# Two orders of work in a hybrid encoder layer: how products of a seven-product scheme alternate, and in which steps of a head no projection stands

## The chip, the cores and the metric

One core of a Trainium2 chip runs the whole program. The metric is device time in microseconds (us), the median of the runs: 1865.62 us for the kernel before, from three runs between 1865.60 and 1866.13 us. The engines are TensorE (PE, matrix products), VectorE (DVE), ScalarE (ACT), GpSimd (POOL) and the queue of SyncE (SP), which issues the transfers. Each takes its instructions strictly in program order and waits on semaphores.

## The reference

One layer, 512 tokens of width 2048. The stages that the change touches are the combined input projection and, per head (8 of them), the gated linear recurrence and the neighbourhood attention.

```python
h = _rms(x, norm_g[i])
u = h @ w_in[i]
(hq, hi, hf_fwd, hf_bwd, hgate, nq, nk, nv, ngate, m_a, m_b) = jnp.split(u, _SPLITS, axis=-1)
oa = _hgrn2_bidir(hq, hi, hf_fwd, hf_bwd, lower[i, 0], lower[i, 1])   # two scans, 128 x 128 state
oa = _rms(oa, hgrn_onorm[i]).reshape(B, S, HG_W).astype(x.dtype)
ya = (oa * jax.nn.silu(hgate)) @ w_branch_a[i]
q = _rms(nq.reshape(B, S, NA_HEADS, NA_HD), na_qnorm[i])
k = _rms(nk.reshape(B, S, NA_HEADS, NA_HD), na_knorm[i])
ob = _neighbourhood_attention(q, k, v, na_rpb[i])
yb = (ob * jax.nn.silu(ngate)) @ w_branch_b[i]
y = jax.nn.sigmoid(m_a) * ya + jax.nn.sigmoid(m_b) * yb
x = x + y @ w_out[i]
g = jax.nn.sigmoid(_rms(x, ple_norm[i]) @ w_ple_gate[i])
x = x + (p[i] @ w_ple[i]) * g
```

## The kernel before

Every large product is made of three passes: each float32 operand is split into a high part (ACT copies it, rounded) and a low part (DVE subtracts), and PE adds high x high, low x high and high x low. A block of weights is therefore loaded by SP, then split by ACT, then by DVE, then used by PE, in rings of three slots. PE is kept busy from end to end; what is written around it is the order in which the other engines feed it.

The program has these stages in order: normalising and turning x; gate columns by a seven-product (Strassen-like) scheme; two **row groups**, which compute the value columns of the two branches; eight **heads**; the merge; the output projection and the last gated addition.

**Row groups.** A group (`g`) has 28 rows `j`: seven products `u` of four chunks `kp` each. A row is 12 matmuls of 512 columns. The order is `row_unit(j)`. Products 0, 1 and 6 take their weights as loaded. Products 2, 3, 5 and 4 take a difference of weight blocks, which DVE forms in place in `r_in` (`row_sum`, L1381) from a block that an earlier product used. ACT's split of such a row (`row_hi`, L432) waits for that sum (semaphore `r_sum`, numbered by `ROW_SUMS`); of any other row, for its load. DVE's own split is `row_lo` (L438). Both splits wait until PE has finished the row three places back (`p_unit`). On DVE a step `j` of the group is: split row `j`, then perhaps an eviction of two finished PSUM banks (`row_evict`, L1396 to L1420), then the sum of row `j + 2` if it has one. Products 2 and 3 alternate in pairs of chunks (rows 8 to 15: 2 2 3 3 2 2 3 3), then 6 and 5 (rows 16 to 23), so that two rows lie between the use of a block and the use of the sum formed on top of it. Of the four slots of `r_in` that loads pass through, each is refilled by `row_fetch` when the row four places back in the stream of loads has given it up.

**Heads.** A head has 14 projection units (7 tiles of 128 columns, two units of 24 matmuls each) and 18 steps. `STEP_UNIT` says in which step a unit stands: PE computes that unit at the start of the step, and ACT and DVE split the unit two places ahead of it (`split_hi` L334, `split_lo` L343). Each engine's loop over the steps then adds the work of the recurrence of head `h` and, in steps 0 to 7, the attention of head `h - 1` (`late`). Before, steps 7, 10, 14 and 16 have no unit. What matters here of PE's steps: step 6 ends with the last value product of the attention of the head before (L2004), which waits for ACT's copy of the transposed probabilities (`prob_t`, L1102). Step 8 begins the recurrence with `intra(h, 0)` (L1928). Step 11 has `intra(h, 1)` (L1938 first), which waits for `q_side`, four query products of the backward direction on DVE (L1487). Step 13 has `updates(h, 1)` and `mean_square(h, 0)` (L1950, L1971, L1972). Step 15 has `mean_square(h, 1)`, which waits for `sq_lo_done` (DVE L1548, behind ACT's L1057, L1075 and L1060, which wait for `mean_square(h, 0)`), and `outputs(h)` (L1966), which waits for `state_ready` (DVE L1539 and L1543, which wait for `updates(h, 1)`). Step 17 has `mean_square(h, 2)`.

Of the kernel before, what the change touches and what calls it, by code (L numbers as in the profile page):

```python
# [49 lines left out]
def build_kernel(nc, x, p, norm_g, w_in, hgrn_lb, hgrn_onorm, na_qnorm, na_knorm, na_rpb,  # L50
# [20 lines left out]
    TILES = [HQ, HF, HB, HG, NQ, NK, NG]  # L71
    TA = {j: n + 1 for n, j in enumerate(TILES)}
    NJ, NU = len(TILES), 2 * len(TILES)
    STEPS = 18
    STEP_UNIT = {i: n for n, i in enumerate(i for i in range(STEPS) if i not in (7, 10, 14, 16))}
    U_MERGE = H * NU
    U_BRANCH = U_MERGE + 8
    U_OUT = U_BRANCH + 2 * KT
# [29 lines left out]
    with ExitStack() as ctx:  # L108
# [5 lines left out]
        def sem(name):  # L114
            return ctx.enter_context(nc.semaphore(name))
# [124 lines left out]
        qhi_done, qlo_done, p_unit, p_sum, p_evict = (sem(n) for n in ("qhi_done", "qlo_done", "p_unit", "p_sum", "p_evict"))  # L240
# [5 lines left out]
        r_sum, r_p1, r_evict = (sem(n) for n in ("r_sum", "r_p1", "r_evict"))  # L246
# [80 lines left out]
        def split_hi(act, us, i, width=1024):  # L327
            s = us.slot(i)
            act.wait_ge(raw_ready[s], us.fills(i) * 16)
            if not us.reuses(i):  # L330
                act.wait_ge(p_unit, P_ALL - 4)
            else:
                act.wait_ge(unit_done, us.num(i) - (RING - 1))
            nc.scalar.activation(w_hi[:, s, 0:width], w_raw[:, s, 0:width], ACT.Copy).then_inc(hi_done, 1)  # L334

        def split_lo(dve, us, i, width=1024):
            s = us.slot(i)
            dve.wait_ge(hi_done, us.num(i) + 1)
            if not us.reuses(i):
                dve.wait_ge(p_unit, P_ALL - 4)  # L340
            else:
                dve.wait_ge(unit_done, us.num(i) - (RING - 1))
            nc.vector.tensor_tensor(w_lo[:, s, 0:width], w_raw[:, s, 0:width],  # L343
                                    w_hi[:, s, 0:width].bitcast(F32), ALU.subtract).then_inc(lo_done, 1)
# [18 lines left out]
        def p_num(r, b, u):  # L363
            return r * 21 + (PLAIN + 7 * b + u)
# [14 lines left out]
        def row_unit(j):  # L379

            if j < 8:
                return (0, 1)[j % 2], j // 2
            if j < 24:
                return ((2, 3), (6, 5))[j // 8 - 1][j // 2 % 2], j % 2 + j % 8 // 4 * 2
            return 4, j - 24

        ROW_SIDE = [(0, 0), (0, 1), 1, 2, (1, 1), 3, 4]
        ROW_PAIR = {0: 0, 1: 1, 2: 2, 3: 3, 5: 0, 6: 1, 4: 3}
        ROW_AT = {row_unit(j): j for j in range(28)}
        ROW_SUMS = {**{8 + n: n + 1 for n in range(8)}, **{(18, 19, 22, 23)[n]: 9 + n for n in range(4)}, **{24 + n: 13 + n for n in range(4)}}  # L390

        def row_bank(u, t):
            n = 2 * ROW_PAIR[u] + t
# [2 lines left out]
        def row_chain(kp):  # L396
            return (2, 3, 0, 1)[kp]

        def row_stream(j):

            return j // 2 if j < 8 else j - 4 if j < 24 else (22, 23, 20, 21)[j - 24]

        STREAM_UNIT = {row_stream(j): j for j in range(28) if row_unit(j)[0]}

        def row_load(g, j):

            u, kp = row_unit(j)
            kh, nh = {0: (0, 0), 1: (1, 0), 2: (0, 1), 3: (1, 1), 6: (1, 1), 5: (0, 1), 4: (1, 0)}[u]
            if u == 0:
                return row_chain(kp), g + 1, kh, nh, kp  # L410
            n = row_stream(j)
            return 4 + n % 4, g * 6 + n // 4 + 1, kh, nh, kp

        def row_slot(j):

            u, kp = row_unit(j)
            if u in (0, 2, 3, 4):
                return row_chain(kp)
            return row_load(0, j - 2 if u == 5 else j)[0]

        def row_ready(eng, g, j):
            slot, n = row_load(g, j)[:2]
            eng.wait_ge(r_ready[slot], 16 * n)

        def row_hi(act, g, j):
            num = P_ROWS + 28 * g + j
            if j in ROW_SUMS:
                act.wait_ge(r_sum, 16 * g + ROW_SUMS[j])
            else:
                row_ready(act, g, j)  # L430
            act.wait_ge(p_unit, num - 2)
            nc.scalar.activation(q_hi[:, num % RING, :], r_in[:, row_slot(j), :], ACT.Copy).then_inc(qhi_done, 1)  # L432

        def row_lo(dve, g, j):
            num = P_ROWS + 28 * g + j
            dve.wait_ge(qhi_done, num + 1)
            dve.wait_ge(p_unit, num - 2)
            nc.vector.tensor_tensor(q_lo[:, num % RING, :], r_in[:, row_slot(j), :],  # L438
                                    q_hi[:, num % RING, :].bitcast(F32), ALU.subtract).then_inc(qlo_done, 1)
# [74 lines left out]
        def branch_of(i):  # L514

            return (i % 2, i // 2) if i < 4 else (i // 2, i % 2)
# [24 lines left out]
        def _(sp):  # L541
# [46 lines left out]
            def row_fetch(g, j):  # L588

                slot, n, kh, nh, kp = row_load(g, j)  # L590
                first = P_ROWS + 28 * g
                if g == 0 and j in (0, 2, 4, 6):
                    sp.wait_ge(qlo_done, p_num(0, len(BLOCKS) - (2 if kp < 2 else 1), (5, 6)[kp % 2]) + 1)
                elif g == 0 and j in (1, 3):
                    sp.wait_ge(qlo_done, p_num(0, len(BLOCKS) - 1, 4) + 1)
                elif g == 0 and j in (5, 7):
                    sp.wait_ge(c_stored[kp - 2], 16 * LOOPS)
                elif j in (0, 2, 4, 6):
                    sp.wait_ge(qlo_done, first - 4 + kp + 1)
                else:  # L600
                    n = row_stream(j) - 4
                    o = STREAM_UNIT[n % 24]
                    base, sums = (first, 16 * g) if n >= 0 else (first - 28, 16 * g - 16)
                    if o < 8:
                        sp.wait_ge(qlo_done, base + o + 1)
                    elif row_unit(o)[0] == 6:
                        sp.wait_ge(qlo_done, base + o + 3)
                    else:
                        sp.wait_ge(r_sum, sums + ROW_SUMS[o])
                c = COL[(HI, NV)[g]] + 512 * nh  # L610
                dst = r_in[:, slot, :].rearrange("p (k n) -> p k n", k=2)
                k0 = 8 * kh + 2 * kp
                sp.dma_start(dst, win_v[:, k0:k0 + 2, c:c + 512]).then_inc(r_ready[slot], 16)
# [78 lines left out]
            for i in range(2 * KT):  # L692
                n, b = branch_of(i)
# [211 lines left out]
        def _(act):  # L905
# [198 lines left out]
            def head(h):  # L1104
                us = Units(NU * h)
                for i in range(STEPS):
                    if i in STEP_UNIT:
                        split_hi(act, us, STEP_UNIT[i] + AHEAD)
                    if h > 0:
# [145 lines left out]
        def _(dve):  # L1255
# [115 lines left out]
            def row_sum(g, j):  # L1371

                u, kp = row_unit(j)
                row_ready(dve, g, j)
                if u in (3, 4):
                    dve.wait_ge(r_sum, 16 * g + ROW_SUMS[ROW_AT[(2 if u == 3 else 3, kp)]])
                if u == 5:
                    o, x, y = row_slot(j), row_slot(j), row_load(g, j)[0]
                else:
                    o, x, y = row_slot(j), row_load(g, j)[0], row_slot(j)  # L1380
                TT(r_in[:, o, :], r_in[:, x, :], r_in[:, y, :], ALU.subtract).then_inc(r_sum, 1)  # L1381
# [40 lines left out]
            for g in range(GROUPS):  # L1422
                for j in range(28):
                    row_lo(dve, g, j)
                    if g == 0 and j in (1, 2):
                        evict(LOOPS - 1, 2, j + 4)
                    if g and j == 2:
                        row_evict(g - 1, 6)
                    for n, at in enumerate((11, 18, 19, 25, 26, 27)):
                        if j == at:  # L1430
                            row_evict(g, n)
                    if j + 2 in ROW_SUMS:
                        row_sum(g, j + 2)
            split_lo(dve, Units(0), 0)
            row_evict(GROUPS - 1, 6)
            split_lo(dve, Units(0), 1)
# [166 lines left out]
            def head(h):  # L1603
                us = Units(NU * h)
                for i in range(STEPS):
                    if i in STEP_UNIT:
                        split_lo(dve, us, STEP_UNIT[i] + AHEAD)
                    if h > 0:
# [182 lines left out]
        def _(pe):  # L1791
# [216 lines left out]
            def head(h):  # L2008
                us = Units(NU * h)
                for i in range(STEPS):  # L2010
                    if i in STEP_UNIT:
                        u = STEP_UNIT[i]
                        n = NJ * h + u // 2
# [179 lines left out]
```

## Time and profile before

| | us |
|---|---|
| median of the runs | 1865.62 |
| the profiled execution, its own time | 1865.62 |
| its span, first to last instruction | 1863.9 |
| TensorE matmul busy | 1803.9 (97%) |
| VectorE busy | 1193.5 (64%) |
| ScalarE busy | 835.3 (45%) |
| GpSimd busy | 197.1 (11%) |
| mean granted TensorE clock | 0.985 of full |

The page's busy time of PE counts each matmul with its drain, so back-to-back matmuls overlap and the distance between their starts says how fast PE goes. "Idle before" is the time an engine stood still ahead of an instruction, with the instruction elsewhere that ended the wait. The row groups lie at 317 to 469 us of the span, the heads from 471 us, one every 99 us.

### The profile page before, as it was taken

Reading aid. Unit: us, or ns where it says so; the run is one execution under the profiler, and the core shown is the slowest. Engines: PE = TensorE matmul, PEld = TensorE weight load, DVE = VectorE, ACT = ScalarE, POOL = GpSimd, SP = SyncE. Lnnn points to the kernel's source line nnn. Section 1 sums busy time; section 2 is a strip of 40 time slices with the busy share of each in tenths; the row PEclk is TensorE's granted clock in tenths of the full one; section 3 lists DMA queues with packets and bytes.
Section 4 is the critical chain, followed back from the end, with each engine's and each line's share of the span. In section 5 each row is a group of like instructions: output and inputs, shape, how many; then the busy total and the mean of one; then the engine's idle time right before and its main releaser. Section 6 shows DMA issues by size and latency. Waiting matters only on the chain.

```text
span 1863.9 us, 24074 instructions
## 1 busy us (share of the span) xinstructions
PE 1803.9 (97%) x9337; PEld 1551.5 (83%) x9337; DVE 1193.5 (64%) x1408; ACT 835.3 (45%) x1133; POOL 197.1 (11%) x205
## 2 busy tenths in 40 slices
PE   6999999999999999999999999999999999999998
PEld 5899999888778787878787887878888888888887
DVE  6977776788577778686877767776444432244332
ACT  7444444443556556474747464645322232234221
POOL 4000000000130304040302112220000000000000
PEclk9999999999999999999999999999999999999999
DMA  7343444675523232323233231324545535565332
GB/s 227 92 122 114 149 132 141 198 259 163 161 71 108 84 97 88 102 85 89 82 99 91 74 112 55 110 78 153 174 137 152 157 131 163 167 240 180 127 131 75
DMA packets 287661, 240.89 MB, mean 129 GB/s; under 512 B 9657, under 2 KB 233944, under 8 KB 286032
## 3 DMA queue, kind: packets, MB, share of 16 engines
q1 hardware_dynamic: 284096, 227.59, 39.8%
q0 software_dynamic: 3472, 12.05, 1.8%
q8 instruction: 60, 0.98, 0.2%
q14 instruction: 33, 0.27, 0.0%
HBM read 210.80 MB, written 28.80 MB: 129 GB/s over the span
## 4 chain that ended last, share of the span: by engine, by line
PE 76%; DVE 12%; ACT 7%; issue 3%; DMA 1%; SPq 0%; ACTq 0%; DVEq 0%
PE mm_ps L1869 8%; PE mm_ps L1871 8%; PE mm_ps L1870 8%; PE mm_ps L2094 5%; PE mm_ps L2095 5%; PE mm_ps L2093 5%; DVE dif L1476 3%; PE ax_ps L1938 2%; PE ax_ps L1856 2%; PE ax_ps L1858 2%; PE ax_ps L1857 2%; PE ax_ps L1871 2%; PE ax_ps L1870 2%; PE ax_ps L1869 2%; PE ax_ps L2095 2%
## 5 line engine op out<-in xcount | busy, mean ns | idle before, releaser
L343 DVE TENSOR_TENSOR w_lo<-w_raw,w_hi 128x1024 fp32r<-128x1024 f32 (+1 forms) x200 | 271.6, 1365 | 382.5 <-ACT w_hi L334 382.3
L334 ACT ACTIVATE w_hi<-w_raw 128x1024 fp32r<-128x1024 f32 (+1 forms) x200 | 226.8, 1138 | 427.4 <-PE ax_ps L2095 208.5
L1869 PE MATMUL mm_ps<-act_hl,w_hi 128*128 128x512 f32 x960 | 384.6, 401 | 1.3 <-DVE w_lo L343 1.3
L1871 PE MATMUL mm_ps<-act_hl,w_lo 128*128 128x512 f32 x960 | 374.7, 390 | 0.0
L1870 PE MATMUL mm_ps<-act_hl,w_hi 128*128 128x512 f32 x960 | 374.3, 390 | 0.0
L1871 PEld LDWEIGHTS mm_ps<-act_hl,w_lo 128*128 128x128 f32 x960 | 180.1, 188 | 38.9
L1869 PEld LDWEIGHTS mm_ps<-act_hl,w_hi 128*128 128x128 f32 x960 | 180.6, 188 | 36.8 <-issue 1.7
L1870 PEld LDWEIGHTS mm_ps<-act_hl,w_hi 128*128 128x128 f32 x960 | 180.6, 188 | 35.3
L962 ACT ACTIVATE q_hi<-q_raw 128x1024 fp32r<-128x1024 f32 x84 | 87.6, 1057 | 141.7 <-DVE q_raw L1319 81.2
L2093 PE MATMUL mm_ps<-w_hi,act_hl 128*128 128x512 f32 x384 | 149.9, 390 | 0.0
L2095 PE MATMUL mm_ps<-w_lo,act_hl 128*128 128x512 f32 x384 | 149.4, 389 | 0.0
L2094 PE MATMUL mm_ps<-w_hi,act_hl 128*128 128x512 f32 x384 | 149.4, 389 | 0.0
L1310 DVE TENSOR_TENSOR q_lo<-q_raw,q_hi 128x1024 fp32r<-128x1024 f32 x84 | 101.8, 1223 | 52.7 <-ACT q_hi L962 52.2
L829 POOL TENSOR_TENSOR key<-key,low_h 128x512 f32<-128x512 f32 x16 | 19.0, 1187 | 874.1 <-ACT key L1069 874.1
L432 ACT ACTIVATE q_hi<-r_in 128x1024 fp32r<-128x1024 f32 x56 | 59.5, 1062 | 90.8 <-PE ax_ps L1910 47.7
L1476 DVE TENSOR_TENSOR dif<-cum 128x512 f32<-128x512 f32 x96 | 90.5, 956 | 0.5
L438 DVE TENSOR_TENSOR q_lo<-r_in,q_hi 128x1024 fp32r<-128x1024 f32 x56 | 68.5, 1222 | 28.1 <-ACT q_hi L432 27.9
L2095 PEld LDWEIGHTS mm_ps<-w_lo,act_hl 128*128 128x128 f32 x384 | 72.1, 188 | 14.9
L2093 PEld LDWEIGHTS mm_ps<-w_hi,act_hl 128*128 128x128 f32 x384 | 72.1, 188 | 14.9
L2094 PEld LDWEIGHTS mm_ps<-w_hi,act_hl 128*128 128x128 f32 x384 | 72.1, 188 | 14.8
L1856 PE MATMUL ax_ps<-s_hl,q_hi 128*128 128x256 f32 x288 | 81.6, 283 | 1.8 <-DVE q_lo L1310 1.8
L1857 PE MATMUL ax_ps<-s_hl,q_hi 128*128 128x256 f32 x288 | 81.5, 283 | 0.0
(299 smaller groups left out, 3818.5 us busy)
## 6 DMA issues: line engine op xcount, KB each, us to landing
w_raw<-in_w_in SPq DMA_DIRECT2D x120, 512.0 KB, 3.8
q_raw<-in_w_in SPq DMA_DIRECT2D x56, 512.0 KB, 5.8
r_in<-in_w_in SPq DMA_DIRECT2D x56, 512.0 KB, 4.7
w_raw<-in_w_ple_gate SPq DMA_DIRECT2D x20, 768.0 KB, 4.4
w_raw<-in_w_out SPq DMA_DIRECT2D x16, 768.0 KB, 4.3
w_raw<-in_w_branch_a SPq DMA_DIRECT2D x16, 512.0 KB, 3.7
w_raw<-in_w_branch_b SPq DMA_DIRECT2D x16, 512.0 KB, 3.7
g_ab<-gate_dram SPq DMA_DIRECT2D x14, 512.0 KB, 4.2
```

What stands on the lines that cost most here:

```text
L334: nc.scalar.activation(w_hi[:, s, 0:width], w_raw[:, s, 0:width], ACT.Copy).then_inc(hi_done, 1)
L343: nc.vector.tensor_tensor(w_lo[:, s, 0:width], w_raw[:, s, 0:width], w_hi[:, s, 0:width].bitcast(F32), ALU.subtract).then_inc(lo_done, 1)
L1310: TT(q_lo[:, s, :], quarter(b, P_QUARTER[u]), q_hi[:, s, :].bitcast(F32), ALU.subtract).then_inc(qlo_done, 1)
L1476: TT(dif[:, n % 2, :].rearrange("p (b w) -> p b w", w=w), v, ref, ALU.subtract).then_inc(dif_ready, 1)
L1856: MM(bank, wh, m[:, 0], start=k == 0, stop=False)
L1857: MM(bank, wh, m[:, 1], start=False, stop=False)
L1869: MM(bank, wh, m_hi[:, k0 + k, :], start=start and k == 0, stop=False)
L1870: MM(bank, wh, m_lo[:, k0 + k, :], start=False, stop=False)
L1871: mm = MM(bank, wl, m_hi[:, k0 + k, :], start=False, stop=stop and k == kn - 1)
L2093: MM(o, a_h, wh, start=start, stop=False)
L2094: MM(o, a_l, wh, start=False, stop=False)
L2095: mm = MM(o, a_h, wl, start=False, stop=stop)
```

## The change

There are two edits. In the heads, the unit of a tile now stands in the two steps that carry the tile's own number, so that steps 6, 7, 14 and 15 have no unit (before: 7, 10, 14, 16). In the row groups, products 2 and 3 alternate chunk by chunk (2 3 2 3 ...), and so do 6 and 5; DVE forms the sum of row `j + 1` instead of row `j + 2` at step `j`; product 4's loads are taken in the order of its rows. The semaphore counts of the loads follow from that.

```diff
-    STEP_UNIT = {i: n for n, i in enumerate(i for i in range(STEPS) if i not in (7, 10, 14, 16))}
+    STEP_UNIT = {i: 2 * TILES.index(i // 2) + i % 2 for i in range(STEPS) if i // 2 in TILES}
...
             if j < 8:
                 return (0, 1)[j % 2], j // 2
+            if j < 16:
+                return (2, 3)[j % 2], (j - 8) // 2
             if j < 24:
-                return ((2, 3), (6, 5))[j // 8 - 1][j // 2 % 2], j % 2 + j % 8 // 4 * 2
+                return (6, 5)[j % 2], (j - 16) // 2
             return 4, j - 24
...
-        ROW_SUMS = {**{8 + n: n + 1 for n in range(8)}, **{(18, 19, 22, 23)[n]: 9 + n for n in range(4)}, **{24 + n: 13 + n for n in range(4)}}
+        ROW_SUMS = {**{8 + n: n + 1 for n in range(8)}, **{17 + 2 * n: 9 + n for n in range(4)}, **{24 + n: 13 + n for n in range(4)}}
...
-            return j // 2 if j < 8 else j - 4 if j < 24 else (22, 23, 20, 21)[j - 24]
...
+            return {1: 0, 3: 1, 5: 2, 7: 3}[j] if j < 8 else j - 4
...
-            return row_load(0, j - 2 if u == 5 else j)[0]
+            return row_load(0, j - 1 if u == 5 else j)[0]
...
+                elif j in (1, 3, 5, 7):
+                    sp.wait_ge(r_sum, 16 * (g - 1) + ROW_SUMS[24 + kp])
+                elif j in (8, 9, 10, 11):
+                    sp.wait_ge(qlo_done, first + 2 * (j - 8) + 2)
+                elif j < 20:
+                    sp.wait_ge(r_sum, 16 * g + ROW_SUMS[j - 4])
+                elif j % 2 == 0:
+                    sp.wait_ge(qlo_done, first + j - 4 + 2)
                 else:
...
+                    sp.wait_ge(r_sum, 16 * g + ROW_SUMS[j - 4])
...
-                    if j + 2 in ROW_SUMS:
-                        row_sum(g, j + 2)
+                    if j + 1 in ROW_SUMS:
+                        row_sum(g, j + 1)
```

DVE in the second row group, rows 17 to 21, before. L438 splits a row's weights, L1381 forms a sum, L1399 and L1402 evict; the first row here is the split of row 17.

```order
L438 TENSOR_TENSOR q_lo<-r_in,q_hi 128x1024
L1381 TENSOR_TENSOR r_in<-r_in 128x1024
L438 TENSOR_TENSOR q_lo<-r_in,q_hi 128x1024
L1399 TENSOR_TENSOR r_u<-ax_ps,r_u 128x512 x2
L438 TENSOR_TENSOR q_lo<-r_in,q_hi 128x1024
L1402 TENSOR_TENSOR r_u<-ax_ps,r_u 128x512 x2
L438 TENSOR_TENSOR q_lo<-r_in,q_hi 128x1024
L1381 TENSOR_TENSOR r_in<-r_in 128x1024
L438 TENSOR_TENSOR q_lo<-r_in,q_hi 128x1024
```

The same stretch after the change, where every line number is one lower (L437 splits, L1380 sums); the first row here is the splits of rows 17 and 18.

```order
L437 TENSOR_TENSOR q_lo<-r_in,q_hi 128x1024 x2
L1398 TENSOR_TENSOR r_u<-ax_ps,r_u 128x512 x2
L1380 TENSOR_TENSOR r_in<-r_in 128x1024
L437 TENSOR_TENSOR q_lo<-r_in,q_hi 128x1024
L1401 TENSOR_TENSOR r_u<-ax_ps,r_u 128x512 x2
L437 TENSOR_TENSOR q_lo<-r_in,q_hi 128x1024
L1380 TENSOR_TENSOR r_in<-r_in 128x1024
L437 TENSOR_TENSOR q_lo<-r_in,q_hi 128x1024 x2
```

The sum that row 19 needs stood ahead of the split of row 18 and now stands behind it and behind an eviction, directly ahead of the split of row 19; row 21's sum likewise stands directly ahead of its split.

PE in a head, steps 13 to 16, before: the last rows of the 12th unit, `updates(h, 1)` (L1950), `mean_square(h, 0)` (L1971, L1972) and the first rows of the 13th unit.

```order
L1869 MATMUL mm_ps<-act_hl,w_hi 128x512
L1870 MATMUL mm_ps<-act_hl,w_hi 128x512
L1871 MATMUL mm_ps<-act_hl,w_lo 128x512
L1950 MATMUL ax_ps<-val,st_kt 128x128 x3
L1971 MATMUL ax_ps<-squares,mean_w 128x512
L1972 MATMUL ax_ps<-squares,mean_w 128x512
L1869 MATMUL mm_ps<-act_hl,w_hi 128x512
```

The same place after the change, `outputs(h)` (L1965) only begun.

```order
L1870 MATMUL mm_ps<-act_hl,w_lo 128x512
L1949 MATMUL ax_ps<-val,st_kt 128x128 x3
L1970 MATMUL ax_ps<-squares,mean_w 128x512
L1971 MATMUL ax_ps<-squares,mean_w 128x512
L1970 MATMUL ax_ps<-squares,mean_w 128x512
L1971 MATMUL ax_ps<-squares,mean_w 128x512
L1965 MATMUL ax_ps<-base_k,val 128x128
```

The 13th unit is gone from between the first and the second mean square: it now comes behind `outputs(h)`.

PE in steps 5 and 6 of heads 1 to 7, before: the transposed probabilities (L1994) and the value products (L2004) of the head before.

```order
L1871 MATMUL mm_ps<-act_hl,w_lo 128x512
L1994 MATMUL ax_ps<-ident,prob 128x128 x2
L2004 MATMUL ax_ps<-prob_t,n_v 128x128 x2
L1869 MATMUL mm_ps<-act_hl,w_hi 128x512
L1870 MATMUL mm_ps<-act_hl,w_hi 128x512
```

The same steps after the change (L1993 and L2003).

```order
L1870 MATMUL mm_ps<-act_hl,w_lo 128x512
L1993 MATMUL ax_ps<-ident,prob 128x128 x2
L2003 MATMUL ax_ps<-prob_t,n_v 128x128 x4
L1868 MATMUL mm_ps<-act_hl,w_hi 128x512
L1869 MATMUL mm_ps<-act_hl,w_hi 128x512
```

The last two value products stood behind the 7th unit and now follow the two before them at once.

## Rows read from the trace of the kernel before

**Rows 1.** The page: span, and TensorE's busy time, share and instructions.
```profile
span 1863.9 us, 24074 instructions
PE 1803.9 (97%) x9337; PEld 1551.5 (83%) x9337; DVE 1193.5 (64%) x1408; ACT 835.3 (45%) x1133; POOL 197.1 (11%) x205
```

**Rows 2.** Waits, whole span: line waited for; us in total, times, longest.
```profile
PE ax_ps L1938 <- DVE lev_q L1487: 33.7, 8, 4.3
...
PE mm_ps L1869 <- DVE w_lo L343: 1.3, 1, 1.3
```

**Rows 3.** Timeline, PE, first and last matmul of the row groups: start, length.
```profile
316.89 0.40 PE L1908 MATMUL mm_ps<-q_hi,act_hl 128*128 128x512 f32 x1
...
469.15 0.39 PE L1910 MATMUL ax_ps<-q_lo,act_hl 128*128 128x512 f32 x1
```

**Rows 4.** Timeline, DVE, second row group, in brackets the idle time before.
```profile
440.67 1.23 DVE L438 TENSOR_TENSOR q_lo<-r_in,q_hi 128x1024 fp32r<-128x1024 f32 x1 [0.29 <-ACT q_hi L432]
...
457.68 1.22 DVE L1381 TENSOR_TENSOR r_in<-r_in 128x1024 f32<-128x1024 f32 x1
458.81 1.22 DVE L438 TENSOR_TENSOR q_lo<-r_in,q_hi 128x1024 fp32r<-128x1024 f32 x1
459.95 0.68 DVE L1408 TENSOR_TENSOR r_c<-mm_ps,r_u 128x512 f32<-128x512 f32 x1
...
461.14 1.21 DVE L1381 TENSOR_TENSOR r_in<-r_in 128x1024 f32<-128x1024 f32 x1
```

**Rows 5.** Timeline, ACT, second row group.
```profile
439.58 1.06 ACT L432 ACTIVATE q_hi<-r_in 128x1024 fp32r<-128x1024 f32 x1 [1.66 <-PE ax_ps L1910]
...
458.93 1.06 ACT L432 ACTIVATE q_hi<-r_in 128x1024 fp32r<-128x1024 f32 x1 [1.21 <-DVE r_in L1381]
```

**Rows 6.** The page, DMA issues: KB each, median us to landing.
```profile
r_in<-in_w_in SPq DMA_DIRECT2D x56, 512.0 KB, 4.7
```

**Rows 7.** Timeline, PE, sixth head (index 5): its small products between units.
```profile
998.22 0.48 PE L1869 MATMUL mm_ps<-act_hl,w_hi 128*128 128x512 f32 x1
...
1026.95 3.78 PE L1938 MATMUL ax_ps<-lev_q,lev_k 128*128 128x128 f32 x16 [4.25 <-DVE lev_q L1487]
...
1046.18 0.40 PE L1972 MATMUL ax_ps<-squares,mean_w 128*128 128x512 f32 x1
...
1051.89 0.39 PE L1971 MATMUL ax_ps<-squares,mean_w 128*128 128x512 f32 x1
...
1052.34 0.38 PE L1966 MATMUL ax_ps<-base_k,val 128*128 128x128 f32 x2
...
1054.49 0.48 PE L1869 MATMUL mm_ps<-act_hl,w_hi 128*128 128x512 f32 x1
```

**Rows 8.** Timeline, ACT, same head: step 6, step 14.
```profile
1000.45 1.04 ACT L334 ACTIVATE w_hi<-w_raw 128x1024 fp32r<-128x1024 f32 x1
1001.40 0.36 ACT L1102 ACTIVATE prob_t<-ax_ps 128x256 f32<-128x256 f32 x1
...
1046.61 0.69 ACT L1057 ACTIVATE rms<-ax_ps,eps_c 128x512 f32<-128x512 f32 x1 [5.96 <-PE ax_ps L1972]
```

**Rows 9.** Timeline, DVE, same head: steps 8 and 9, step 10, step 14.
```profile
1012.22 2.35 DVE L343 TENSOR_TENSOR w_lo<-w_raw,w_hi 128x1024 fp32r<-128x1024 f32 x2
...
1025.95 0.94 DVE L1487 TENSOR_TENSOR lev_q<-lev_q,qry 128x256 f32<-128x256 f32 x1
...
1048.48 0.69 DVE L1548 TENSOR_TENSOR squares<-temp,squares 128x512 fp32r<-128x512 f32 x1 [5.65 <-ACT squares L1060]
...
1050.07 0.73 DVE L1543 SCALAR_TENSOR_TENSOR state<-state,tot,ax_ps 128x128 f32<-128x128 f32 x2
```

**Rows 10.** Windows of the same head: length, then busy time of each engine; PEclk is the third from the end.
```profile
1024.00:1026.00 2.00, 0.00 (x0) 0.00 (x0) 2.00 (x4) 2.00 (x5) 1.48 (x2) 0.84 0.00 0
1031.00:1032.00 1.00, 1.00 (x6) 1.00 (x6) 0.93 (x4) 0.00 (x0) 1.00 (x2) 0.50 1.12 327
1032.00:1033.00 1.00, 1.00 (x8) 0.93 (x7) 1.00 (x1) 0.25 (x1) 0.27 (x1) 0.90 0.25 71
```

More of the change, by code:

```diff
@@ L388, in build_kernel @@
         ROW_PAIR = {0: 0, 1: 1, 2: 2, 3: 3, 5: 0, 6: 1, 4: 3}
-        ROW_AT = {row_unit(j): j for j in range(28)}
-        ROW_SUMS = {**{8 + n: n + 1 for n in range(8)}, **{(18, 19, 22, 23)[n]: 9 + n for n in range(4)}, **{24 + n: 13 + n for n in range(4)}}
+        ROW_SUMS = {**{8 + n: n + 1 for n in range(8)}, **{17 + 2 * n: 9 + n for n in range(4)}, **{24 + n: 13 + n for n in range(4)}}
         def row_bank(u, t):
@@ L399, in row_stream @@
         def row_stream(j):
-            return j // 2 if j < 8 else j - 4 if j < 24 else (22, 23, 20, 21)[j - 24]
-        STREAM_UNIT = {row_stream(j): j for j in range(28) if row_unit(j)[0]}
+            return {1: 0, 3: 1, 5: 2, 7: 3}[j] if j < 8 else j - 4
         def row_load(g, j):
@@ L599, in row_fetch @@
                     sp.wait_ge(qlo_done, first - 4 + kp + 1)
-                else:
[L601 to L609, printed above, removed]
+                elif j in (1, 3, 5, 7):
[6 more added lines that the diff above has]
+                    sp.wait_ge(qlo_done, first + j - 4 + 2)
+                else:
+                    sp.wait_ge(r_sum, 16 * g + ROW_SUMS[j - 4])
                 c = COL[(HI, NV)[g]] + 512 * nh
@@ L1375, in row_sum @@
                 if u in (3, 4):
-                    dve.wait_ge(r_sum, 16 * g + ROW_SUMS[ROW_AT[(2 if u == 3 else 3, kp)]])
+                    dve.wait_ge(r_sum, 16 * g + ROW_SUMS[8 + 2 * kp + (u == 4)])
                 if u == 5:
```

## The prediction

> **What bounds the kernel now.** I read the page first, then the waits, then the timelines of one row group and one head. TensorE is busy for 1803.9 of 1863.9 us [rows 1], and apart from the start of the program it waits at only two places [rows 2]: 33.7 us in eight waits of about 4.2 us, one per head, where `intra(h, 1)` (L1938) needs the query products of DVE (L1487), and once 1.3 us at the first unit of the heads. So PE's own stream is the time, and any wait that the new order adds to it is added to the span. What the other engines lose counts only where it reaches PE. The profiled execution took 1865.62 us, its span 1863.9 with 1.7 us around it, and it is the median run, so differences of the span carry over one to one.
>
> **Row groups: what the new order costs.** The matmuls of the rows start from 316.89 to 469.15 us without a gap [rows 3]: 672 of them, 56 rows of 12, so 0.227 us apiece and 2.72 us a row. Any row prepared in less than 2.72 us costs nothing.
>
> Before, the sum for row j + 2 stood ahead of the split of row j + 1, so ACT could split row j + 1 while DVE summed. A row then costs DVE a split and a sum, 1.13 us each from start to start (457.68 to 458.81 to 459.95 [rows 4]), 2.27 in all. After, every row with a sum is one chain: DVE's split of row j, its sum for j + 1 (1.14 after the split began), ACT's high part (457.68 to 458.93, 1.25 [rows 4, 5]), DVE's split of j + 1 (439.58 to 440.67, 1.09 [rows 4, 5]). That is 3.48 us, 0.76 more than PE takes. An eviction between split and sum adds 1.19 (459.95 to 461.14 [rows 4]).
>
> The cushion: ACT starts a split 0.16 us after PE's boundary between rows (316.89 + 45 x 2.72 = 439.42, against 439.58 [rows 3, 5]), and DVE is done 1.09 + 1.23 later; the row is due two rows, 5.45 us, after that boundary. That leaves 2.97 us. Rows 8 to 15 all have a sum: 8 x 0.76 + 1.19 (the eviction of step 11) = 7.27, less 2.97, is 4.3 us of waits.
>
> Rows 16 to 23 alternate a row without a sum (1.14 on DVE: gains 1.58) and one with (loses 0.76), with evictions at steps 18 and 19. A load also enters: row 18's may start only when row 15 is split, and takes 4.7 us to land [rows 6], so its gain shrinks by 1.3, and row 22's by 0.2. Cushion row by row from zero: +1.58, +0.82, +1.12, then row 19 needs 1.95 and PE waits 0.8; +0.39, then 0.4 short at row 21; +1.38, +0.62. Rows 24 to 27 need 0.76, 0.76, 1.95 and 1.95 (evictions of steps 25 and 26): 4.8 short. Sum 6.0. A group loses 10.3 us, two lose 20.6, less the 1.3 us of waiting at the first unit, which the later end of the rows hides: **+19.3 us**. Bounds: with loads that never delay, 8.8 a group, so +16; with each load landing 0.7 us later, 12 a group, so +23.
>
> **Heads, steps 13 to 16.** Before, the 13th unit (1046.4 to 1051.89 [rows 7]) lay between the first and the second mean square and covered the chain on ACT and DVE. Now PE comes to the second mean square at once. From the start of ACT's root, 1046.61 [rows 8], which follows PE's last matmul of the first mean square directly (1046.18 + 0.40 [rows 7]), DVE ends the squares at 1048.48 + 0.69 = 1049.17 [rows 9]: PE waits 2.6 us. The second mean square takes 0.6 with its drain, to 1049.8; the states are ready at 1050.07 + 0.73 = 1050.80 [rows 9]: PE waits 1.0 more. Then `outputs`, 2.15 us (1052.34 to 1054.49 [rows 7]), to 1052.97, and the 13th unit, 5.5 us, to 1058.45, where before the next unit started at 1054.49. **+4.0 us per head, 32 us in eight.** The units behind it are split long before; DVE's reciprocals run on beneath them.
>
> **Heads, steps 5 to 11.** Without a unit in step 6, PE comes to the last value products at 998.22 [rows 7], where ACT's copy (L1102) is still behind the exponentials. ACT no longer has a split to do first, so the copy starts at 1000.45 instead of 1001.40 and ends by 1000.8 [rows 8]: PE waits 2.6 us in heads 1 to 7. This costs nothing by itself, because it comes ahead of the 4.25 us wait at `intra(h, 1)`, and that wait is set by ACT and DVE, not by PE: the same three splits of DVE (units 9, 10, 11 of the head) lie ahead of the query products before and after, only one of them moves from ahead of the forward direction's products to the middle of the backward ones, where ACT, with a split of its own now in front of the sigmoid, is about 0.1 to 0.3 us later. So `intra(h, 1)` starts 0.2 us later, **+1.6 us** in eight heads, and PE waits there for 4.25 + 0.2 - 2.6 = 1.9 us. In head 0, which has no attention before it, the wait stays about 4.
>
> **The clock.** In the wait of 4.25 us the granted clock falls: the window 1024 to 1026 has 0.84, so half rate from about 1025.36; 1031 to 1032 has 0.50, and 1032 to 1033 0.90, so full rate from 1032.2 [rows 10]. Of these 6.8 us PE works 5.25 (from 1026.95 [rows 7]) and loses half, 2.6. With a wait of only 1.9 us I take it that the clock stays: **-18.2 us** for seven heads. Bounds: none of it returns (0), or all.
>
> The wait of steps 14 and 15 is 2.6 us, 0.6 of work, and 1.0; that of step 6 is 2.6. Both lie between what I can read, so their price is bounded from both sides: nothing, or a fall of 6.8 us at half rate that begins near the end of the wait, 2.6 to 3.4 us of PE. At step 6 the slack of 1.9 takes part of it, 1.3 is left. I take half of the heads for the first (3.5 x 3.0 = 10.5) and one head for the second (1.3): **+11.8**. Together both bounds are 0 and 8 x 3.0 + 7 x 1.3 = 33.
>
> The Trainium skill's TensorE: Matmul & The Clock Gate, section HAM oscillation, says that waits which last long enough return the array to half rate each time and that this is paid again at every return. By that rule alone seven falls would go with the long waits, which are cut in two, and the total would be the 1900 below; the trace shows the fall in the 4.25 us wait and no wait of 2.6 us, so it neither confirms nor denies it for the new ones.
>
> **Sum.** 19.3 + 32 + 1.6 - 18.2 + 11.8 = 46.5 us; 1865.6 + 46.5 = **1912 us**.
>
> **Rivals.**
> - *The clock stays up in every new wait.* The sum without 11.8: 1900. For it: both waits are 1.6 us shorter than the one that is seen to fall. Against: steps 14 and 15 have 3.6 us of idleness in 4.2.
> - *It falls at every one of them.* 1900 + 33 = 1933.
> - *The rows hide their chain.* If ACT and DVE overlap more than the starts show, the rows cost nothing: 1912 - 19 = 1893. For it: DVE is busy only 2.27 us of 2.72 in a row before. Against: sum, high part and low part of one row depend on each other, and no other row's work can be put between.
> - *The decays come early and the change wins.* With the unit gone from step 6, DVE's split of 1.14 us is out of the way of the forward decays. If that carried through to `intra(h, 1)`, so that PE found its queries ready, 33.7 us of waits and 8 x 2.6 of slow clock (55 together) would go, and 4.0 of step 14 would be paid. Were the rows hidden as well, 1865.6 - 55 + 32 = 1843; with the rows at their price, 1862. It decides when DVE's chain shortens by over 4.25 us per head. Against it: between the two DVE splits of 1012.22 [rows 9] and the queries, all of DVE's and ACT's work is still to be done, and the split comes back there.
>
> **How the numbers follow.** 0.42 for the forecast's own case (some falls, 1904 to 1922), 0.20 for no falls, 0.20 for all of them or nearly, 0.09 for the rows hidden or half hidden, 0.05 for a loss above 1935 (a chain mis-sized), 0.04 for the early decays. The range leaves out the last two and the ends of the others: 1889 to 1933. About 0.2% (3.7 us) is what a measurement of this kernel can tell from no change. Faster by more than that takes the early decays and hidden rows, 0.02; within it, 0.02; slower 0.96.
>
> **What would show it.** In the changed kernel's waits: ACT's splits (L431) waiting on DVE's sums (L1380) in most rows of 8 to 27, and PE's L1907 waiting on DVE's L437 for about 20 us in all, none before row 10 of a group; PE's L1970 waiting on DVE's squares (L1547) 8 times for 2.6 us and L1965 on the states (L1542) for 1.0; L2003 waiting on ACT's L1101 7 times for 2.6; L1937 down to about 1.9 in heads 1 to 7; full clock through `intra(h, 1)` there. I am wrong if PE's rows stay dense, if the wait at L1937 keeps its 4.2 us behind a wait at L2003 (then ACT and DVE are bound by PE's progress after all, and seven heads cost 2.6 more each), or if it vanishes.

## The result, and the profile after

The changed kernel takes 1913.85 us (median of 4 runs, 1911.56 to 1914.99) against 1865.88 us before in the same comparison: ratio 1.0251, 95% interval 1.0233 to 1.0268, slower. The prediction was 1912, range 1889 to 1933. Each line number from L344 on may stand one lower than before. The profiled execution took 1912.12 us. The page, whose busy shares answer to [rows 1]:

```profile
span 1910.4 us, 24074 instructions
PE 1821.2 (95%) x9337; PEld 1553.5 (81%) x9337; DVE 1190.1 (62%) x1408; ACT 835.8 (44%) x1133; POOL 200.1 (10%) x205
```

The span of the profiled execution grew by 46.5 us with the same instructions, the median by 48.0. What PE waited for, in all, times, longest (before: [rows 2]):

```profile
PE ax_ps L1970 <- DVE squares L1547: 21.9, 8, 2.7
PE ax_ps L2003 <- ACT prob_t L1101: 16.8, 7, 2.4
...
PE ax_ps L1907 <- DVE q_lo L437: 13.3, 14, 1.7
PE ax_ps L1965 <- DVE state L1542: 6.9, 8, 0.9
PE ax_ps L1937 <- DVE lev_q L1486: 4.6, 8, 3.4
...
PE mm_ps L1868 <- DVE w_lo L343: 0.3, 1, 0.3
```

The wait at `intra(h, 1)`, 33.7 us before, is down to 4.6, of which 3.4 lie in head 0; four waits have come that were not there. In order of the span, from the timeline of PE, start and length of the matmuls that bound the stages:

```profile
316.88 0.40 PE L1907 MATMUL mm_ps<-q_hi,act_hl 128*128 128x512 f32 x1
...
487.51 0.39 PE L1909 MATMUL ax_ps<-q_lo,act_hl 128*128 128x512 f32 x1
487.74 0.39 PE L1868 MATMUL mm_ps<-act_hl,w_hi 128*128 128x512 f32 x1
...
592.63 0.38 PE L1982 MATMUL ax_ps<-n_k,n_q 128*128 128x256 f32 x1
...
1309.37 0.38 PE L1982 MATMUL ax_ps<-n_k,n_q 128*128 128x256 f32 x1
```

| stage | before | after | difference |
|---|---|---|---|
| row groups, first to last matmul | 152.3 | 170.6 | +18.4 |
| last row to the first unit | 1.7 | 0.2 | -1.5 |
| head 0, first unit to the first score product (L1983, L1982) | 99.8 | 104.9 | +5.1 |
| seven periods, from that product to the last head's | 693.3 | 716.7 | +23.5 |
| from the last head's product to the end of the span | 600.0 | 601.0 | +1.0 |

The columns of before are 316.89 and 469.15 [rows 3], the first unit at 470.85 and the score products at 570.64 and 1263.90. Of the 1.0 us in the last stretch, 0.8 is a wait of PE at L2104 for DVE's L1767, which the trace of the kernel before doesn't list; why it came was not followed up, and the prediction had no term for it.

**Rows, after.** DVE, then ACT (start, length, idle before), to be held against [rows 4, 5]:

```profile
342.32 1.23 DVE L437 TENSOR_TENSOR q_lo<-r_in,q_hi 128x1024 fp32r<-128x1024 f32 x1 [1.13 <-ACT q_hi L431]
343.47 1.22 DVE L1380 TENSOR_TENSOR r_in<-r_in 128x1024 f32<-128x1024 f32 x1
345.81 1.23 DVE L437 TENSOR_TENSOR q_lo<-r_in,q_hi 128x1024 fp32r<-128x1024 f32 x1 [1.13 <-ACT q_hi L431]
346.96 0.68 DVE L1395 TENSOR_TENSOR r_c<-mm_ps,r_u 128x512 f32<-128x512 f32 x1
...
348.15 1.22 DVE L1380 TENSOR_TENSOR r_in<-r_in 128x1024 f32<-128x1024 f32 x1
350.49 1.23 DVE L437 TENSOR_TENSOR q_lo<-r_in,q_hi 128x1024 fp32r<-128x1024 f32 x1 [1.12 <-ACT q_hi L431]
...
344.72 1.06 ACT L431 ACTIVATE q_hi<-r_in 128x1024 fp32r<-128x1024 f32 x1 [1.46 <-DVE r_in L1380]
```

From split to split it is 3.49 us (342.32 to 345.81), 4.68 with an eviction between. Both engines stand idle in each turn, DVE 1.13 us for ACT and ACT 1.46 us or more for DVE: neither is full, the chain through both is. The 13.3 us of listed waits at L1907 are less than the 18.4 us by which the rows stretched, since a listed wait begins when the matmul before has drained (about 0.16 us later than its successor could have started), and gaps shorter than that are not listed.

**A head, after.** PE, the small products of the head that answers to [rows 7], one head earlier (index 4), and the clock in three windows (length, busy times, PEclk third from the end):

```profile
933.70 0.71 PE L2003 MATMUL ax_ps<-prob_t,n_v 128*128 128x128 f32 x4 [2.40 <-ACT prob_t L1101]
...
959.94 0.82 PE L1937 MATMUL ax_ps<-lev_q,lev_k 128*128 128x128 f32 x5 [0.16 <-DVE lev_q L1486]
...
976.66 0.40 PE L1971 MATMUL ax_ps<-squares,mean_w 128*128 128x512 f32 x1
979.80 0.47 PE L1970 MATMUL ax_ps<-squares,mean_w 128*128 128x512 f32 x1 [2.74 <-DVE squares L1547]
980.11 0.40 PE L1971 MATMUL ax_ps<-squares,mean_w 128*128 128x512 f32 x1
981.43 0.46 PE L1965 MATMUL ax_ps<-base_k,val 128*128 128x128 f32 x2 [0.92 <-DVE state L1542]
...
933.00:934.17 1.17, 0.47 (x5) 0.47 (x5) 1.17 (x2) 1.15 (x3) 1.17 (x1) 1.00 0.00 0
934.17:941.33 7.16, 7.16 (x27) 5.72 (x26) 6.67 (x10) 5.34 (x11) 4.47 (x5) 0.76 0.00 0
...
981.43:985.06 3.63, 3.63 (x21) 3.63 (x21) 3.60 (x2) 0.00 (x0) 0.00 (x0) 0.60 0.02 5
```

The waits have the lengths that were worked out (2.4 and 2.7 + 0.9 against 2.6 and 2.6 + 1.0). In this head the clock was full through both waits and fell just behind them: 0.76 of full over the 7.16 us of the unit after the first, a unit that takes 5.55 at full rate, so 1.6 lost; and 0.60 over the outputs, 3.63 us instead of 2.15. It fell at both places in all the heads that have them, seven at step 6 and eight at steps 14 and 15. In head 0 it fell already inside the wait at step 15 and stayed at half for 6.8 us, not 3.4; from the end of that wait on:

```profile
569.71:575.94 6.23, 5.79 (x23) 5.11 (x24) 6.12 (x7) 0.39 (x2) 0.00 (x0) 0.50 0.00 0
```

At `intra(h, 1)` of heads 1 to 7, where the kernel before falls to half each time, it stayed full.

### The profile page after: what moved, and what is told of

Same layout as the page of the kernel before. It is cut to its first block, busy times and chain, and to the rows that moved or that the text cites. A ratio compares the mean times of both kernels' runs of the same rounds, so it can differ in the third digit from the quotient of the medians.

```text
span 1910.4 us, 24074 instructions
## 1 busy us (share of the span) xinstructions
PE 1821.2 (95%) x9337; PEld 1553.5 (81%) x9337; DVE 1190.1 (62%) x1408; ACT 835.8 (44%) x1133; POOL 200.1 (10%) x205
## 4 chain that ended last, share of the span: by engine, by line
PE 71%; DVE 15%; ACT 8%; issue 5%; DMA 1%; DVEq 0%; SPq 0%; ACTq 0%
PE mm_ps L1868 8%; PE mm_ps L1870 8%; PE mm_ps L1869 8%; PE mm_ps L2093 4%; PE mm_ps L2094 4%; PE mm_ps L2092 4%; PE ax_ps L1855 2%; PE ax_ps L1857 2%; PE ax_ps L1856 2%; PE ax_ps L1870 2%; PE ax_ps L1869 2%; PE ax_ps L1868 2%; DVE w_lo L343 2%; DVE dif L1475 2%; PE ax_ps L2094 2%
## 5 line engine op out<-in xcount | busy, mean ns | idle before, releaser
L1868 PE MATMUL mm_ps<-act_hl,w_hi 128*128 128x512 f32 x960 | 390.2, 407 | 0.3 <-DVE w_lo L343 0.3
L1869 PE MATMUL mm_ps<-act_hl,w_hi 128*128 128x512 f32 x960 | 379.4, 395 | 0.0
L1870 PE MATMUL mm_ps<-act_hl,w_lo 128*128 128x512 f32 x960 | 378.9, 395 | 0.0
L1868 PEld LDWEIGHTS mm_ps<-act_hl,w_hi 128*128 128x128 f32 x960 | 184.3, 192 | 36.8 <-issue 0.7
L1869 PEld LDWEIGHTS mm_ps<-act_hl,w_hi 128*128 128x128 f32 x960 | 184.2, 192 | 36.2
L437 DVE TENSOR_TENSOR q_lo<-r_in,q_hi 128x1024 fp32r<-128x1024 f32 x56 | 68.0, 1224 | 52.4 <-ACT q_hi L431 52.4
L1855 PE MATMUL ax_ps<-s_hl,q_hi 128*128 128x256 f32 x288 | 81.7, 284 | 1.8 <-DVE q_lo L1309 1.8
L1857 PE MATMUL ax_ps<-s_hl,q_lo 128*128 128x256 f32 x288 | 81.6, 283 | 0.0
```

What stands on the lines that cost most here:

```text
L1855: MM(bank, wh, m[:, 0], start=k == 0, stop=False)
L1857: mm = MM(bank, wl, m[:, 0], start=False, stop=k == 7)
L1868: MM(bank, wh, m_hi[:, k0 + k, :], start=start and k == 0, stop=False)
L1869: MM(bank, wh, m_lo[:, k0 + k, :], start=False, stop=False)
L1870: mm = MM(bank, wl, m_hi[:, k0 + k, :], start=False, stop=stop and k == kn - 1)
```

## Experiments

The theory on record: the two edits are separate and add; the rows cost their chain; in the heads the wait of steps 14 and 15 is real, that of step 6 is taken out of the wait at `intra(h, 1)`. The rivals: part is given back elsewhere; PE's progress, not the chain of ACT and DVE, sets `intra(h, 1)`.

**The rows' edit alone.** `rows_only` is the changed kernel with the old line of the heads:

```diff
-    STEP_UNIT = {i: 2 * TILES.index(i // 2) + i % 2 for i in range(STEPS) if i // 2 in TILES}
+    STEP_UNIT = {i: n for n, i in enumerate(i for i in range(STEPS) if i not in (7, 10, 14, 16))}
```

> Only the row groups of the change; the heads' steps as before. Theory: the chain split, sum, high part, split of 3.48 us a row is the whole cost and it ends with the rows: rows stretch by 18.3 us as in the changed kernel, less 1.0 to 1.4 at the first unit, so +17, 1882 to 1884 us, and no half clock beyond that of before. Rival (the rows' cost is partly given back, since the heads start at another point or because loads later in the program arrive earlier): under +10, below 1876.

Measured: 1880.2 us (1880.02 to 1883.44), ratio 1.0082 (1.0065 to 1.0099) to 1865.24. The profiled run had a span of 1881.7 and the same 13.3 us of waits in 14 places as above. The waits behind them (33.6 at `intra(h, 1)`) are as before: nothing is given back. The median is 2 us under the expected range; the profiled execution, 1883.44, lies in it.

**The heads' edit alone.** `heads_only` is the kernel before with the opposite replacement.

> Only the steps of the heads as in the change; the row groups as before. Theory: +3.35 us for heads 1 to 7 and about +5 for head 0, so +29, 1893 to 1897 us; waits at the second mean square 2.7, at the outputs 0.9, at the last value products 2.4, each of the two places followed by a short half clock. Rival (the two edits help each other, the late rows shift the heads against the clock): more than 4 us off the sum of the two parts, 46.5 less the rows' 17.

Measured: 1896.45 us (1893.31 to 1897.19), ratio 1.0166 (1.0149 to 1.0183). The periods of a head settle at 102.39 us, as in the changed kernel, 3.4 above the 99.0 of before. The parts are 15.0 + 31.2 = 46.2 us over 1865.24, against 48.0 for both together by the medians; the edits add to within 1.8 us, where the runs of the changed kernel lie 3.4 us apart.

**Step 6 alone.** `step6_gap`:

```diff
-    STEP_UNIT = {... if i not in (7, 10, 14, 16))}
+    STEP_UNIT = {... if i not in (6, 7, 14, 16))}
```

> Of the heads' edit only this: steps without a unit are 6, 7, 14, 16 (before 7, 10, 14, 16), so the 7th to 9th units come one step later and the last four stay. Theory (ACT and DVE set the start of intra(h, 1), PE's wait at step 6 is taken out of the wait there): intra(h, 1) starts 0.2 us later in each head, PE comes to it warm, so 2.4 us less per head in heads 1 to 7: about -17, 1849 us. Rival (PE's progress sets it): the 2.4 us wait and a half clock of 1.7 come on top, +29, 1894 us.

Measured: 1848.27 us (1848.1 to 1848.38), ratio 0.9911 (0.9894 to 0.9927): faster than before, as the theory had it to 1 us. PE's waits in the heads, whole span:

```profile
PE ax_ps L2004 <- ACT prob_t L1102: 16.8, 7, 2.4
...
PE ax_ps L1938 <- DVE lev_q L1487: 8.0, 8, 3.4
```

The clock behind the wait of step 6 in two heads (windows of 5 us from the end of the wait), and each head's wait at `intra(h, 1)`:

```profile
796.33:801.33 5.00, 5.00 (x24) 4.23 (x25) 4.51 (x7) 4.96 (x8) 2.57 (x3) 1.00 0.00 0
822.55 0.38 PE L1938 MATMUL ax_ps<-lev_q,lev_k 128*128 128x128 f32 x1 [1.75 <-DVE lev_q L1487]
...
892.97:897.97 5.00, 5.00 (x17) 4.05 (x18) 4.51 (x7) 4.96 (x8) 2.56 (x3) 0.66 0.00 0
919.21 0.38 PE L1938 MATMUL ax_ps<-lev_q,lev_k 128*128 128x128 f32 x1 [0.16 <-DVE lev_q L1487]
```

The 16.8 us at step 6 are the same as in the changed kernel, and yet the period of a head fell from 99.0 to 96.6. In this run the clock fell behind or in the wait of step 6 in five of the seven heads and stayed up in two; where it fell, the wait at `intra(h, 1)` is 0.16 to 0.39 us, where it stayed up, 1.75, and all seven periods are 96.6. So both the wait and the slow clock of step 6 are paid out of slack, which rules out the rival that PE's progress sets the start of `intra(h, 1)` in this order.

**Step 15 alone.** `step15_gap` has (7, 10, 14, 15) in the same place.

> Of the heads' edit only this: steps without a unit are 7, 10, 14, 15, so only the 13th unit moves, from step 15 to step 16. Theory: waits of 2.7 and 0.9 us and 0.3 of drain, then a half clock that costs 1.7, while the 4.25 us wait at intra(h, 1) and its 2.6 of half clock stay: +5.6 us a head, +45 in all, 1911 us. Rival (DVE and ACT are freed by the later unit and intra(h, 1) of the next head comes earlier, so part is given back there): +30 or less, 1895 us.

Measured: 1918.96 us (1917.87 to 1920.28), ratio 1.0291 (1.0274 to 1.0309), 53.7 us slower, where 45 were expected and the rival had 30 or less. Nothing is given back: the waits at `intra(h, 1)` are 33.6 us as before. PE and the clock of one head:

```profile
1081.00 0.67 PE L1971 MATMUL ax_ps<-squares,mean_w 128*128 128x512 f32 x1 [2.74 <-DVE squares L1548]
...
1082.62 0.77 PE L1966 MATMUL ax_ps<-base_k,val 128*128 128x128 f32 x2 [0.53 <-DVE state L1543]
...
1081.00:1087.00 6.00, 5.47 (x23) 4.78 (x23) 5.89 (x7) 0.16 (x2) 0.00 (x0) 0.51 0.00 0
```

The miss is the clock. It already was at half for the second mean square (0.67 us for what takes 0.47), and the trace has 6.8 us at half there in the seven heads behind head 0, not the 3.4 that the changed kernel has at this place in its seven. A head costs 6.8 more, not 5.6. The waits came as worked out, the price of a fall varies.

Together the two halves account for the edit of the heads: moving the 13th unit alone costs 6.8 us a head, moving the 7th to 9th gives back 2.4, which makes 4.4, where the changed kernel has 3.4. The 1.0 between them is the clock and one wait: a fall of 3.4 instead of 6.8 us costs about 1.4 us less, and the wait for the states is 0.4 us longer (0.92 against 0.53).

**Is it a chain, or DVE's amount of work?** `rows_evict_last` is `rows_only` with the eviction behind the sum; the same DVE instructions in another order.

```diff
-                    for n, at in enumerate((11, 18, 19, 25, 26, 27)):
-                        if j == at:
-                            row_evict(g, n)
                     if j + 1 in ROW_SUMS:
                         row_sum(g, j + 1)
+                    for n, at in enumerate((11, 18, 19, 25, 26, 27)):
+                        if j == at:
+                            row_evict(g, n)
```

> The row groups of the change alone, with one line moved: at a step DVE forms the sum of row j + 1 first and evicts afterwards. Theory (the chain split, sum, high part, split is what costs, and DVE stands idle 1.1 us in it while ACT makes the high part): the evictions of steps 11, 18, 25 and 26 drop out of the chain into that idle time, 1.1 of 1.19 us each, so 4.4 us less in each group, rows stretched by about 9 instead of 18, and 1872 us against 1880 for the row groups of the change. Rival (DVE's amount of work or the loads set the pace): no change, 1880.

Measured: 1874.87 us (1873.12 to 1875.88), ratio 1.0054 (1.0037 to 1.0070). PE's wait for row splits, and DVE at the eviction of step 11:

```profile
PE ax_ps L1907 <- DVE q_lo L437: 4.7, 10, 0.5
...
345.47 1.22 DVE L437 TENSOR_TENSOR q_lo<-r_in,q_hi 128x1024 fp32r<-128x1024 f32 x1 [1.13 <-ACT q_hi L431]
346.61 1.22 DVE L1380 TENSOR_TENSOR r_in<-r_in 128x1024 f32<-128x1024 f32 x1
347.75 0.68 DVE L1395 TENSOR_TENSOR r_c<-mm_ps,r_u 128x512 f32<-128x512 f32 x1
...
348.96 1.22 DVE L437 TENSOR_TENSOR q_lo<-r_in,q_hi 128x1024 fp32r<-128x1024 f32 x1
```

The eviction fills exactly the idle time before the next split, which comes 3.49 us after the last instead of 4.68. The rows stretched by 9.2 us instead of 18.4, as worked out; the first unit behind them waits again (2.2 us) and takes part of it, which the expected 1872 had left out. The rival is out: with the same work of DVE and the same loads, half of the rows' stretch went with the order, so it was the dependence and not the amount of work.

**More units ahead of `intra(h, 1)`.** `early_unit` has (10, 14, 16, 17).

> Heads with no unit in steps 10, 14, 16, 17; row groups as before. One unit more (11 instead of 10) stands ahead of intra(h, 1), none in step 17. Theory (PE's wait at intra(h, 1) is filled by any unit put ahead of it, since ACT and DVE set its end): the 4.25 us wait and its half clock vanish, and a wait of about 3.2 us at the third mean square takes their place, with a half clock of 1.7: 97 us a head instead of 99, 1850 us, about what step6_gap gave. Rival (DVE has one split more ahead of the queries and so keeps PE waiting there too): 1870 or more.

Measured: 1882.17 us (1879.71 to 1882.99), ratio 1.0090 (1.0073 to 1.0107): the theory was wrong here, and by 32 us. PE's waits:

```profile
PE ax_ps L1971 <- DVE squares L1548: 25.0, 8, 3.1
PE ax_ps L1938 <- DVE lev_q L1487: 21.9, 8, 2.7
...
1025.22 0.49 PE L1930 MATMUL ax_ps<-ident,st_k 128*128 128x128 f32 x3
1025.75 0.49 ACT L1050 ACTIVATE st_kt<-ax_ps 128x384 f32<-128x384 f32 x1
```

The wait of 3.1 us is the expected one; but 2.7 stayed at `intra(h, 1)`, though a unit more stood ahead of it. ACT's copy of the turned keys (L1050, last line) comes directly behind the last products of `intra(h, 0)` (L1930), which ended at 1025.7, and ACT and DVE begin the backward direction behind it. The unit put in stood ahead of `intra(h, 0)` and pushed this beginning back. `early_7` puts the empty step at 7 instead of 10, the rest being equal, so that three units and not two lie between `intra(h, 0)` and `intra(h, 1)`. It also tests the rival on record for `early_unit`, one split of DVE more ahead of the queries, since it has as many of them there:

```diff
-    STEP_UNIT = {... if i not in (10, 14, 16, 17))}
+    STEP_UNIT = {... if i not in (7, 14, 16, 17))}
```

> Heads with no unit in steps 7, 14, 16, 17: early_unit with the empty step at 7 instead of 10, the third mean square where it was. So 8 units stand ahead of intra(h, 0) as before, not 9, and three, not two, between intra(h, 0) and intra(h, 1). Theory formed on early_unit's miss (ACT's copy of the turned keys waits for intra(h, 0), and 14.6 to 16 us of ACT and DVE follow it before intra(h, 1): three units of 5.5 us cover them, two don't, and a unit ahead of intra(h, 0) only pushes the chain back): the wait at intra(h, 1) is gone, the wait of 3.1 us at the third mean square and a half clock of about 1.7 stay: 97 us a head, 1846 to 1850 us. Rival (the miss of early_unit came from the empty step 17, from the tail of the head): 1875 to 1885 as there.

Measured: 1841.34 us (1840.14 to 1844.96), ratio 0.9880 (0.9863 to 0.9896), 41 us from its neighbour by the place of one empty step; no wait at `intra(h, 1)` is listed, so the extra split is not what held it up. It is 5 us under the expected range, since the clock did not fall: PE's line, and the seven heads behind head 0 in one window:

```profile
PE ax_ps L1971 <- DVE squares L1548: 25.0, 8, 3.1
...
575.00:1290.00 715.00, 693.16 (x3435) 582.21 (x3435) 540.24 (x697) 416.81 (x641) 148.91 (x129) 1.00 0.33 99
```

A wait of 3.1 us between two dense stretches left the clock up in seven heads of eight, where 2.4 us in the changed kernel brought it down in seven of seven. In `early_unit`, the same wait at the same place, with the same work on both sides, was followed by a fall in five heads of eight. Two of its heads, 5 us from the end of the wait:

```profile
970.11:975.11 5.00, 5.00 (x22) 4.16 (x23) 4.97 (x4) 0.16 (x1) 0.00 (x0) 1.00 0.50 147
1070.09:1075.09 5.00, 5.00 (x15) 3.98 (x16) 4.97 (x4) 0.17 (x1) 0.00 (x0) 0.66 0.50 147
```

**Two steps further.** `early_ms2` is `early_unit`, and `early_ms2b` is `early_7`, with the third mean square behind the first unit of the next head:

```diff
-                    if i == 17:
-                        mean_square(h, 2)
...
             def late(i, g):
+                if i == 0:
+                    mean_square(g, 2)
```

> As early_unit, with the third mean square moved behind the first unit of the next head. Theory: the wait of early_unit at that place is covered by that unit, so little is left of PE's waits in a head; PE's own stream is 92.1 us a head (99.0 less 4.25 and 2.6): 93 to 94 us a head, 1820 to 1826 us. Rival (the chain of ACT and DVE is 95 us or more a head in itself, so the wait only moves to another place): 1836 to 1850.

> As early_ms2, but the step without a unit is 7 instead of 10, so the units 8 to 10 come one step later and the number of units ahead of intra(h, 1) stays 11. Theory: only the number of units between a chain's start and its end counts, so the same time as early_ms2 within 4 us. Rival (an unfilled step 7 brings PE too early to intra(h, 0)): 8 us or more above early_ms2.

Measured: 1867.57 us (1864.95 to 1869.77), ratio 1.0014, which neither text had; and 1839.18 (1837.27 to 1841.35), ratio 0.9859 (0.9842 to 0.9875). Both texts went on record together with that of `early_unit` and rest on the same theory, which fell there; the second, expected within 4 us of the first, is 28 us below it and shows again that the place of the empty step counts. In both the wait of 3.1 us turned into one of 2.2 at the first score product (L1985), for the normalised keys, so it moved more than it went:

```profile
PE ax_ps L1985 <- DVE n_k L1559: 17.8, 8, 2.2
```

`za_late` takes one DVE operation out of that chain:

```diff
-                        dve.wait_ge(osq_ready, h + 1)
...
-                        STT(z_a[:, :], ax_ps[:, 4, :], cols[:, 0:1], gate[:, :], ALU.mult, ALU.mult).then_inc(za_part, 1)
                         normalise(h, 1)
+                        dve.wait_ge(osq_ready, h + 1)
...
+                        STT(z_a[:, :], ax_ps[:, 4, :], cols[:, 0:1], gate[:, :], ALU.mult, ALU.mult).then_inc(za_part, 1)
```

> As early_ms2b, but DVE multiplies out z_a behind the second normalisation instead of ahead of it. Theory (PE's wait of 2.2 to 2.6 us at the first score product is set by the end of that normalisation): 0.66 us a head comes off the wait, and if the clock then stays up more often another 0.5 to 1.5: 1826 to 1834 us against 1839. Rival (DVE's total work sets it, or z_a late delays the third normalisation and the scores behind it): 1839 or more.

Measured: 1831.4 us (1830.11 to 1831.92), ratio 0.9818 (0.9801 to 0.9834), a period of 94.4 us a head; the best version found, 34 us faster than before and 82 faster than the changed kernel.

```profile
PE ax_ps L1985 <- DVE n_k L1559: 12.6, 8, 1.6
PE ax_ps L1996 <- DVE prob L1598: 3.0, 8, 1.3
...
470.00:1300.00 830.00, 813.33 (x3998) 680.06 (x3999) 626.46 (x798) 479.11 (x728) 170.39 (x146) 1.00 0.35 103
```

The wait is shorter by 0.66 us, as expected, and none of the eight is followed by half clock any more (last line: the eight heads in one window), where five of eight were in `early_ms2b`.

## Why the prediction was right, and where it was not

- **Row groups, chain of 3.48 us.** Right: 3.49 in the trace, 4.68 with an eviction against 4.67; shown by `rows_evict_last` to be the dependence. PE's waits at L1907 are listed as 13.3 us, where about 20 had been named as the sign.
- **Row groups, the loads.** Wrong term. The sum had row 18's and row 22's loads land late, 1.5 us a group. In the row groups of the changed kernel ACT and DVE wait for no load of a row. 8.8 a group without them, 17.6 in two, stand against 18.4 measured. With -1.5 instead of -1.3 at the first unit, +16.9 came where +19.3 was written. Two premises were off. Row 18's load does not wait for the split of row 15: by the new code (`elif j < 20`) it waits for the sum of row 14, and the trace has it so. That sum ends at 356.34, SP issues two loads from 356.37 on, row 18's first, and ACT takes rows 17 and 18 in one go from 364.48, while row 15's split begins only at 360.95:

```profile
355.12 1.22 DVE L1380 TENSOR_TENSOR r_in<-r_in 128x1024 f32<-128x1024 f32 x1
356.37 3.85 SPq L612 DMA_DIRECT2D r_in<-in_w_in  x2
364.48 2.01 ACT L431 ACTIVATE q_hi<-r_in 128x1024 fp32r<-128x1024 f32 x2 [2.61 <-DVE r_in L1380]
```

  And the 4.7 us to landing was the median of the whole kernel before; the loads of this stretch (355 to 372 us) landed in 3.5 to 4.5 us.
- **Steps 13 to 16.** Right in kind and size: 2.74 for 2.6 in all eight heads, and 0.92 for 1.0 in seven; in head 0, at half clock already, the second wait was 0.43.
- **Steps 5 to 11.** Right in what decides: 2.40 for 2.6, and `step6_gap` gave -17 as worked out, with the wait at `intra(h, 1)` at 1.75 for 1.9 where the clock stayed up. In the changed kernel that wait is only 0.16, near the vanishing that the prediction named as a sign of being wrong; here it vanished because the slow clock of step 6, which falls in every head, had used the slack up. But the reason given was half of it: that ACT and DVE set the start of `intra(h, 1)` holds as long as their chain has begun in time, and `early_unit` shows that it begins behind `intra(h, 0)`.
- **The clock.** The step that was mis-sized. The forecast's own case, some falls, did not happen: the clock fell at 15 places of 15, which is the rival *It falls at every one of them* (1933), but at about half the price that was put on it. Behind steps 14 and 15 the sum had 3.5 falls at 3.0 us; eight came, seven of them 3.4 us long and worth about 1.7 each, the one in head 0 6.8 us long. At step 6 it had one at 1.3, net of slack; seven came, and cost next to nothing, since their 1.6 to 1.7 us fit in the 1.9 of slack. The two errors, too few falls and too high a price, nearly cancel: seven periods came to +23.5, 3.4 each, where 4.0 + 0.2 - 2.6 + 1.7 = 3.3 with the measured price. That the clock's term came near is luck. The -18.2 for the fall at `intra(h, 1)` is borne out: in heads 1 to 7 it is gone.
- **Head 0.** +5.1, where 4.2 and a share of the falls had been written. Its wait at `intra(h, 1)` stayed, 3.4 for "about 4".
- The total of 46.5 us in the sum equals the 46.5 of the spans (48.0 by the medians) because the rows' 2.4 us too much and the heads' 1.4 too little, with 1.0 behind the heads, cancel. The agreement to a microsecond is luck; that of the waits and of the chain, to a few tenths, is not.
- The rival of a clock that stays up fell with the 15 falls, that of the hidden rows with `rows_only`. The rival of the early decays fell for this change, although the wait at `intra(h, 1)` did vanish: it was spent at step 6 instead. `early_7` shows what was real in it: with a unit in step 10 that stood in step 17 before, the wait and its half clock are gone, for a wait of 3.1 us at the third mean square, and a head takes 95.6 us instead of 99.0.

## What to carry to other kernels

Where one engine is full, read the change as a move of its filling: for each wait, find where the chain of the other engines begins and where it ends, and count the full engine's work between these two points only; work ahead of the beginning pushes the end back. A lookahead cut from two to one turns two half-filled engines into one serial chain without adding an instruction, so add up the chain and compare it with the period of the full engine, not the engines' busy times. A slack that exists just before a known wait is free to spend, and an edit that is slower as a whole may hold a half that is faster: here one of two moves was worth -17 us.

## What the runs showed of the hardware

- The length of a wait of PE alone does not tell whether the clock falls. It fell at all eight waits of 3.9 to 4.3 us in the kernel before and at none of the eight of 1.6 us in `za_late`. Between them: 2.4 us, seven heads of seven in the changed kernel and five of seven in `step6_gap`; 3.1 us, one of eight in `early_7` and five of eight in `early_unit`; 2.2 us, one of eight in `early_ms2` and five of eight in `early_ms2b`. In each of the last two pairs the wait stands at the same place, with the same work on both sides, so the neighbours don't settle it either. What does is open.
- The time at half clock was 3.4 or 6.8 us. It was 6.8 in the waits of 4.25 us [rows 10], where the clock fell inside the wait, but also in seven heads of `step15_gap`, where it fell just behind a wait of 2.7; it was 3.4 at 14 of the 15 new places in the changed kernel. The Trainium skill's TensorE: Matmul & The Clock Gate, section HAM oscillation, has every return to work after a long wait pay for a stretch at half rate; the trace agrees for the 4.25 us waits, and adds that shorter ones can be charged as well, and after the fact.
